# Packing the sample's columns in the feed-forward up products, with the convolution's cached positions in an SBUF staging row

**Profile.** The page is one execution under the profiler, slowest core; times in us unless marked ns, Lnnn a source line. Parts: engine busy times, 40 slices in busy tenths (PEclk is TensorE's granted clock), DMA queues, the critical chain, the costliest instruction groups (busy, mean ns, idle before and its releaser), DMA issues.

```text
span 1687.4 us, 32992 instructions; the slowest of 8 cores (1677.0 to 1687.4 us)
## 1 busy us (share of the span) xinstructions
PE 1561.7 (93%) x11572; PEld 991.3 (59%) x11572; DVE 1114.7 (66%) x2227; ACT 982.6 (58%) x1780; POOL 736.0 (44%) x1012
## 2 busy tenths in 40 slices
PE   1679999889999999999998899987899999999998
PEld 1346666656555555555565567665566666666665
DVE  0256666679963997479834566675897389748972
ACT  2566777555652666267743677846566266627750
POOL 3266575644430444035513757664444044404530
PEclk9879999999999999999998799998999999999999
DMA  9985652247853675448683222105496388638826
GB/s 176 192 149 101 126 103 51 33 72 132 139 106 52 107 132 95 80 71 144 114 157 69 46 39 39 27 9 93 85 167 111 69 167 145 105 69 172 139 62 138
DMA packets 59808, 172.26 MB, mean 102 GB/s; under 512 B 13040, under 2 KB 22768, under 8 KB 59136
## 3 DMA queue, kind: packets, MB, share of 16 engines
q0 software_dynamic: 44768, 146.00, 51.8%
q1 hardware_dynamic: 14880, 24.14, 5.3%
HBM read 301.47 MB, written 11.49 MB: 185 GB/s over the span
## 4 chain that ended last, share of the span: by engine, by line
PE 79%; DVE 7%; DMA 5%; issue 3%; ACT 3%; POOL 2%; another core or an unknown queue 0%; DVEq 0%; ACTq 0%; POOLq 0%
PE ps_ring L610 25%; PE ps_pv L865 20%; PE ps_qkv L610 18%; PE ps_scores L610 13%; DMA sb_OV<-w_in 3%; DMA sb_OV<-w_ada 2%; DVE sb_OV L1250 1%; DVE sb_OV L1252 1%; PE ps_pv L767 1%; PE ps_scores L750 1%; DVE sb_OV L1219 1%; ACT sb_OV L973 1%; POOL sb_OV L1364 1%; PE ps_pv L610 1%; DVE sb_XT L1189 0%
## 5 line engine op out<-in xcount | busy, mean ns | idle before, releaser
L610 PE MATMUL ps_ring<-sb_OV 128*128 128x256 bf16 (+6 forms) x3560 | 510.0, 298 | 18.3 <-DVE sb_OV L1177 7.8
L610 PEld LDWEIGHTS ps_ring<-sb_OV 128*128 128x128 bf16 x3560 | 330.0, 99 | 176.2 <-issue 39.3
L610 PE MATMUL ps_qkv<-sb_OV 128*128 128x370 bf16 (+4 forms) x2080 | 371.5, 333 | 12.4 <-DMA sb_OV<-w_in 6.4
L1408 POOL TENSOR_TENSOR sb_OV<-sb_OV 128x390 bf16<-128x390 f32 (+1 forms) x196 | 193.6, 988 | 270.5 <-ACT sb_OV L1054 152.2
L865 PE MATMUL ps_pv<-sb_OV 128*128 128x390 bf16 (+3 forms) x1920 | 311.1, 321 | 0.0
L610 PEld LDWEIGHTS ps_qkv<-sb_OV 128*128 128x128 bf16 x2080 | 205.2, 100 | 160.9 <-issue 35.0
L865 PEld LDWEIGHTS ps_pv<-sb_OV 128*128 128x128 bf16 x1920 | 187.6, 98 | 116.2
L610 PE MATMUL ps_scores<-sb_OV 128*128 128x370 bf16 (+2 forms) x1408 | 242.9, 326 | 5.1 <-DVE sb_OV L1252 5.1
L610 PEld LDWEIGHTS ps_scores<-sb_OV 128*128 128x128 bf16 x1408 | 137.5, 98 | 95.4 <-issue 7.0
L1261 DVE SCALAR_TENSOR_TENSOR sb_XT<-ps_pv,sb_MOD,sb_XT 128x390 f32<-128x390 f32 (+1 forms) x80 | 48.9, 611 | 185.1 <-PE ps_pv L865 185.1
L1049 ACT ACTIVATE sb_OV<-ps_qkv,sb_small 128x368 f32<-128x368 f32 (+2 forms) x184 | 121.5, 665 | 84.4 <-PE ps_qkv L610 82.9
(11 more groups left out here) (141 smaller groups left out, 1817.9 us busy)
## 6 DMA issues: line engine op xcount, KB each, us to landing
sb_OV<-w_ffn_in POOLq DMA_DIRECT2D x132, 512.0 KB, 6.9
sb_OV<-w_ffn_out POOLq DMA_DIRECT2D x48, 704.0 KB, 7.8
sb_OV<-w_ada POOLq DMA_DIRECT2D x48, 512.0 KB, 9.6
sb_XT<-xT SPq DMA_DIRECT2D x7, 1024.0 KB, 8.6
yT<-sb_XT SPq DMA_DIRECT2D x2, 2944.0 KB, 18.4
sb_OV<-w_in POOLq DMA_DIRECT2D x8, 512.0 KB, 7.0
sb_OV<-w_out POOLq DMA_DIRECT2D x2, 2048.0 KB, 19.4
sb_XT<-xT POOLq DMA_DIRECT2D x3, 1024.0 KB, 33.6
```

The source lines that it names most:

```text
L610: ins = e.matmul(out, a, b, start=i == 0, stop=i == len(pairs) - 1)
L1408: e.tensor_tensor(act_row(A, f, B), as_row(conv[0][i][:, 0:B.OW], f, B), as_row(conv[1][i][:, 0:B.OW], f, B), ALU.mult).then_inc(*POOL_ACT ...
```

**Timings so far.**

- median of 3 runs: 1693.14 us
- profiled execution, its own time: 1688.9 us
- its span on the slowest core (core 7): 1687.4 us
- spans of the 8 cores: 1677.0 to 1687.4 us
- TensorE busy: 1561.7 us, 93%
- VectorE busy: 1114.7 us, 66%
- ScalarE busy: 982.6 us, 58%
- GpSimd busy: 736.0 us, 44%
- busy in 780 to 830 us (last pass, layer 0): TensorE 50.00, VectorE 45.12, ScalarE 37.97, GpSimd 24.88 us
- the same, 1550 to 1580 us (last pass, layer 1): TensorE 30.00, VectorE 27.59, ScalarE 23.35, GpSimd 16.39 us
- duration of the tap operation of L1250, min/median/max: 590 / 606 to 608 / 626 ns
- sub-tile widths, layer 0: 390, 390, 390, 390, 390, 228 + sample
- sub-tile widths, layer 1: 368 five times, 208 + sample

**Task.**

```python
h = _rmsnorm(x, p['g_ffn']) * (1 + sc_f) + sh_f
hu = h @ p['w_ffn_in']                                # 1024 -> 2*2816
ext = jnp.concatenate([conv_prev.astype(hu.dtype), hu], axis=1)   # 2 cached rows ahead
conv = p['conv_b'] + sum(p['conv_w'][j] * ext[:, j:j + t] for j in range(CONV_W))
gate, up = jnp.split(conv, 2, axis=-1)
x = x + g_f * ((jax.nn.silu(gate) * up) @ p['w_ffn_out'])
return x, k, v, vg, ext[:, -(CONV_W - 1):]
```

**Change tried.** The sample's 128 positions stand side by side in the up product (128 columns in place of 160). The positions of a layer are divided anew: widths are 386, 384, 384, 384, 384, 256 + sample in layer 0, and 364, 364, 362, 362, 362, 234 + sample in layer 1. ScalarE copies the cached rows and the sample's up product into a staging row in SBUF of 16 x 10 values (one for each half); the copy of the two last positions for the output reads PSUM as before. In a sample step VectorE adds each tap in two operations, one on the prompt's columns from PSUM and one on the sample's from the staging row. GpSimd's product of a sample step is one operation in place of two.

```diff
--- before.py
+++ after.py
@@ -99,7 +99,7 @@
 
     def __init__(self, s, t0, W, samp, c0):
         self.s, self.t0, self.W, self.samp, self.c0 = s, t0, W, samp, c0
-        self.OW = W + (160 if samp else 0)
+        self.OW = W + (128 if samp else 0)
         self.N = self.OW + 2
         self.AW = W + (128 if samp else 0)
         self.XW = W + (128 if samp else 0)
@@ -147,9 +147,9 @@
 
 def ffn_passes(l):
     t0 = 254 if l == 0 else 384
-    total = NPT - t0 + 160
+    total = NPT - t0 + 128
     widths = [2 * (total // 12 + (1 if 2 * i < total % 12 else 0)) for i in range(6)]
-    widths[5] -= 160
+    widths[5] -= 128
     out = []
     for p in range(3):
         out.append(Pass(l, p, t0, widths[2 * p:2 * p + 2], p == 2))
@@ -492,13 +492,14 @@
 
         cb = Carver()
         WG = [cb.take([8, 256], BF16) for _ in range(NWG)]
-        hF = cb.take([8, 784], BF16)
+        hF = cb.take([8, 776], BF16)
         hsave = cb.take([8, 2], BF16)
         tmpF = [cb.take([2, 392], F32) for _ in range(2)]
         rstdF = cb.take([392], F32)
-        conv = [[cb.take([390], F32) for _ in range(NCV)] for _ in range(2)]
+        conv = [[cb.take([386], F32) for _ in range(NCV)] for _ in range(2)]
         ccS = cb.take([44, 32], F32)
         cvs = cb.take([44, 34], F32)
+        stage = [cb.take([16, 10], F32) for _ in range(2)]
         assert cb.off <= at_vr
         cb.off = at_wout
         at_act = cb.raw((NF * 780 - NROW * 390) * 2)
@@ -1042,10 +1043,11 @@
                             if f == 0 and half == 0:
                                 e.wait_ge(*CC_IN.at(l))
 
-                            rows = ps[:, B.W + 2:B.W + 162].rearrange("p (s t) -> p s t", t=10)
-                            e.activation(rows[:, :, 0:2], ccS[:, j, :].rearrange("p (s r) -> p s r", r=2), AF.Copy).then_inc(*ACT_CC.up((l, v, half, "in")))
-                            e.activation(cvs[:, j, :].rearrange("p (s r) -> p s r", r=2), ps[:, B.W:B.W + 170].rearrange("p (s t) -> p s t", t=10)[:, :, 0:2],
-                                         AF.Copy)._wait_ge(*ACT_CC.at((l, v, half, "in"))).then_inc(*ACT_CC.up((l, v, half)))
+                            if f > 0:
+                                e.wait_ge(*DVE_CONV.at((A.n, v - 2, half, 0)))
+                            e.activation(stage[half][:, :, 0:2], ccS[:, j, :].rearrange("p (s r) -> p s r", r=2), AF.Copy).then_inc(*ACT_CC.up((l, v, half, "in")))
+                            e.activation(stage[half][:, :, 2:10], by_seq(ps[:, B.W + 2:B.N]), AF.Copy).then_inc(*ACT_CC.up((l, v, half, "row")))
+                            e.activation(cvs[:, j, :].rearrange("p (s r) -> p s r", r=2), by_seq(ps[:, B.W:B.W + 136])[:, :, 0:2], AF.Copy).then_inc(*ACT_CC.up((l, v, half)))
                         e.activation(conv[half][t % NCV][:, 0:B.OW], ps[:, 2:B.N], AF.Identity, bias=conv_bT[:, l, j:j + 1], scale=conv_wT[:, l, 2, j:j + 1]).then_inc(
                             *ACT_CONV.up((A.n, v, half)))
                 elif kind == "act":
@@ -1221,13 +1223,10 @@
                     if w > pw:
                         for i in range(2):
                             k, ts = 2 * j + i, by_seq(t[:, i, pw:w])
-                            rows = hF[:, k, c + pw:c + pw + 160].rearrange("p (s t) -> p s t", t=10)[:, :, 2:10]
+                            rows = by_seq(hF[:, k, c + pw:c + w])
                             e.tensor_tensor(ts, ts, mod_col(l, 32 + k, True), ALU.mult)._wait_ge(*DVE_NORM.at((A.n, q, j))).then_inc(*DVE_NORM.up((A.n, "s", j, i)))
                             ins = e.tensor_tensor(rows, ts, mod_col(l, 24 + k, True), ALU.add)._wait_ge(*DVE_NORM.at((A.n, "s", j, i)))
                         ins.then_inc(*DVE_NORM.up((A.n, "s", j)))
-                    if w > pw and j == 3:
-                        gaps = hF[:, :, c + pw:c + pw + 160].rearrange("p k (s t) -> p k s t", t=10)[:, :, :, 0:2]
-                        e.memset(gaps, 0.0).then_inc(*DVE_NORM.up((A.n, "gaps")))
                 elif kind == "front":
                     e.tensor_copy(hF[:, :, 0:2], hsave[:, :, :])._wait_ge(*PE_UP.at(((l, X.p - 1), 2 * NF - 1, 1))).then_inc(*DVE_HALO.up((X.n, "front")))
                 elif kind == "edge":
@@ -1238,7 +1237,7 @@
                     A, c = X, X.W0 + X.W1
                     e.wait_ge(*hf_ready(A, 1, 3))
                     if A.last:
-                        e.wait_ge(*DVE_NORM.at((A.n, "gaps")))
+                        e.wait_ge(*DVE_NORM.at((A.n, "s", 3)))
                     e.tensor_copy(hsave[:, :, :], hF[:, :, c:c + 2])._wait_ge(*DVE_HALO.at((A.n, "front"))).then_inc(*DVE_HALO.up((A.n, "save"), 1))
                     e.wait_ge(*DVE_HALO.at((A.n, "save")))
                     e.tensor_copy(edge, hsave[:, 0, :]).then_inc(*DVE_HALO.up((A.n, "h")))
@@ -1246,11 +1245,17 @@
                     A, v, f, B = X, arg, arg // 2, X.subs[arg % 2]
                     for half in range(2):
                         j = half * NF + f
-                        dst, ps = conv[half][A.turn(v) % NCV][:, 0:B.OW], up_bank(A, v, half)
-                        e.scalar_tensor_tensor(dst, ps[:, 1:B.N - 1], conv_wT[:, l, 1, j:j + 1], dst, ALU.mult, ALU.add)._wait_ge(
-                            *ACT_CONV.at((A.n, v, half))).then_inc(*DVE_CONV.up((A.n, v, half, 1)))
-                        e.scalar_tensor_tensor(dst, ps[:, 0:B.N - 2], conv_wT[:, l, 0, j:j + 1], dst, ALU.mult, ALU.add)._wait_ge(
-                            *DVE_CONV.at((A.n, v, half, 1))).then_inc(*DVE_CONV.up((A.n, v, half, 0)))
+                        dst, ps = conv[half][A.turn(v) % NCV][:, 0:B.W], up_bank(A, v, half)
+                        w0, w1 = (conv_wT[:, l, i, j:j + 1] for i in range(2))
+                        e.scalar_tensor_tensor(dst, ps[:, 1:B.W + 1], w1, dst, ALU.mult, ALU.add)._wait_ge(*ACT_CONV.at((A.n, v, half))).then_inc(*DVE_CONV.up((A.n, v, half, 1)))
+                        if B.samp:
+                            row = by_seq(conv[half][A.turn(v) % NCV][:, B.W:B.OW])
+                            e.scalar_tensor_tensor(row, stage[half][:, :, 1:9], w1, row, ALU.mult, ALU.add).then_inc(*DVE_CONV.up((A.n, v, half, "s")))
+                            e.scalar_tensor_tensor(dst, ps[:, 0:B.W], w0, dst, ALU.mult, ALU.add)._wait_ge(*DVE_CONV.at((A.n, v, half, 1))).then_inc(*DVE_CONV.up((A.n, v, half, "p")))
+                            e.scalar_tensor_tensor(row, stage[half][:, :, 0:8], w0, row, ALU.mult, ALU.add)._wait_ge(
+                                *DVE_CONV.at((A.n, v, half, "s"))).then_inc(*DVE_CONV.up((A.n, v, half, 0)))
+                        else:
+                            e.scalar_tensor_tensor(dst, ps[:, 0:B.W], w0, dst, ALU.mult, ALU.add)._wait_ge(*DVE_CONV.at((A.n, v, half, 1))).then_inc(*DVE_CONV.up((A.n, v, half, 0)))
                 elif kind == "dn":
                     A, m = X, arg
                     for B in A.subs:
@@ -1399,13 +1404,7 @@
                     e.wait_ge(*DVE_CONV.at((A.n, v, 1, 0)))
                     i = A.turn(v) % NCV
                     e.wait_ge(*ACT_SILU.at((A.n, v)))
-                    if B.samp:
-                        row = act_row(A, f, B)
-                        s0, s1 = (conv[h][i][:, B.W + 2:B.W + 162].rearrange("p (s t) -> p s t", t=10)[:, :, 0:8] for h in range(2))
-                        e.tensor_tensor(by_seq(row[:, B.W:B.AW]), s0, s1, ALU.mult).then_inc(*POOL_ACT.up((A.n, v, "s")))
-                        e.tensor_tensor(row[:, 0:B.W], conv[0][i][:, 0:B.W], conv[1][i][:, 0:B.W], ALU.mult).then_inc(*POOL_ACT.up((A.n, v)))
-                    else:
-                        e.tensor_tensor(act_row(A, f, B), as_row(conv[0][i][:, 0:B.OW], f, B), as_row(conv[1][i][:, 0:B.OW], f, B), ALU.mult).then_inc(*POOL_ACT.up((A.n, v)))
+                    e.tensor_tensor(act_row(A, f, B), as_row(conv[0][i][:, 0:B.OW], f, B), as_row(conv[1][i][:, 0:B.OW], f, B), ALU.mult).then_inc(*POOL_ACT.up((A.n, v)))
 
 
         @block.sync
```

**Predicted.** The prediction took TensorE to bound the up steps of passes 0 and 1, and VectorE those of the last pass. 15 us added less 6 saved gave +9, less slack +7: 1700 us, range 1683 to 1715.

**Outcome.** Run time went up by 0.54%.

The changed kernel takes 1701.07 us (median of 6 runs, 1698.79 to 1705.62), the kernel before 1694.3 us (median of 6, 1689.83 to 1695.4): a ratio of 1.0054, 95% interval 1.0041 to 1.0067, or about 9 us slower; the two medians alone lie 6.8 us apart. Medians here are over all executions and ratios over the undisturbed ones alone (in a few executions of the experiments the four cores of a die ran slower, at a lower granted clock), so a ratio is not exactly the quotient of two medians. The profiled execution has a span of 1697.2 us on its slowest core, core 2, at a granted TensorE clock of 0.974, as on core 7 before.

What follows compares the result with a forecast made beforehand.

Steps and rivals of the forecast that it cites:

- TensorE saves about 5.8 us in the up products of passes 0 and 1: Up products, passes 0 and 1: 22 and 20 fewer columns over 352 matmuls save 3.3 + 3.0 us, some 0.5 not binding.
- About 0.6 us of standing a pair, from one meeting with GpSimd's product: Last pass, sample step: VectorE's first staging-row operation waits beside GpSimd's 1.02 us operation, about 0.6 us a pair.
- Pairs of 5.6 and 5.4 us for VectorE: Last pass, layers 0 and 1: VectorE needs this per pair of up steps, 0.3 and 0.4 us over before.
- +15 us in the last pass's up steps, less 2 us that slack absorbs: Last pass: VectorE's excess over 22 pairs a layer adds 15 us; three bank pairs' slack lowers the total from +9 to +7.
- Nothing further at the end of the pass: End of the last pass, before the down product: the predicted sum held no term for a wait there.
- The down products were left out of the sum: Down products of all passes: the prediction counted column changes only in the up products and gave these no term.
- ScalarE fits: Last pass: ScalarE, at 76% and with three small copies added, was claimed to keep up, at no cost in the sum.
- The other side: Last pass: row operations slip past GpSimd's product, TensorE stays the limit, 9 us less, 1684 us; faster by over 0.3%: 0.28.

**Why the prediction was right.**

**The main cause.** The kernel is slower because, in the last pass, VectorE's new operations on the staging row take both data operands from SBUF, and as a rule the first of them in each sample step stands until GpSimd's product of the step before is over: 1.04 us beside a product of 1.00 us, 0.34 us elsewhere. VectorE then needs 5.67 us for a pair of up steps in layer 0 and 5.47 in layer 1, where TensorE alone would need 5.23 and about 4.93. One such meeting came in 21 of the 22 pairs of each layer. With the same four operations reading PSUM in place of the staging row the kernel took 1679.35 us, a ratio to the kernel before of 0.9933 in place of 1.0054; with their operands kept and only their order changed, so that they come after the prompt's four, it took 1679.35 us as well; with GpSimd's product halved in the plain steps of that pass from the fifth hidden chunk on, the long operation shrank by the same 0.41 us as the product and the kernel took 1682.99 us (0.9959). On core 7 the four stages with the sample grew by 17.6 us in all, and the others, whose sub-tiles are narrower, shrank by 9.4 us.

The Trainium skill, SBUF — State Buffer, section "Who interferes with whom", says that a VectorE instruction with two SBUF inputs contends with a GpSimd instruction that reads SBUF; the page's section "Summary: rules for kernel authors" adds that the second one to issue stands until the first is through. The trace agrees for the order GpSimd first: up to 1.15 us with both operands in SBUF, at most 0.343 us where one is in PSUM. For the other order there is only a hint: with the staging row last, a product that began at 726.62 us, while VectorE worked on the staging row until 726.98, took 1.22 us in place of 1.00.

**The direction and the size held.** The forecast was 1700 us and +7 us; measured were 1701.07 us and a ratio of 1.0054, or +9 us (+6.8 us by the medians). The mechanism was foreseen; that the size came so close is in part luck, as errors of several us in the last pass nearly cancel. The sum behind it, step by step:

- *TensorE saves about 5.8 us in the up products of passes 0 and 1.* This held where it can be read alone: the up stages of pass 1 became 1.8 us shorter in each layer, at 12 columns and 352 matmuls each. Pass 0's share, an estimate of 2.6 us at the same price for its 10 and 8 columns, is hidden in stages with attention that scatter by more than that.
- *About 0.6 us of standing a pair, from one meeting with GpSimd's product.* It held in place and cause; it measured 0.70 us (1.04 less 0.34). It came from the kernel before: an addition of two SBUF operands had taken 0.29 us as a rule and once 1.08 us, and over 500 convolution operations with an operand in PSUM none over 0.626 us. At the place in the timeline that the forecast pointed to, VectorE's operation reads PSUM and overlaps the product freely, so it shows no standing. The one long addition stands elsewhere; it began 0.03 us after a product and ended 0.15 us after it:

```profile
1192.67 0.96 POOL L1408 TENSOR_TENSOR sb_XT<-sb_OV 128x368 bf16<-128x368 f32 x1 [3.49 <-DVE sb_OV L1252]
1192.70 1.08 DVE L1197 TENSOR_TENSOR sb_XT<-sb_XT,sb_OV 128x128 f32<-128x128 f32 x1
```

- *Pairs of 5.6 and 5.4 us for VectorE.* Measured 5.67 and 5.47 us. The forecast's own terms, 4.9 and 4.7 us without standing and 0.6 us of it, add up to 5.5 and 5.3 only, which would have given about 11 us over the 22 pairs of each layer and not 15; it named nothing for the other 0.1 us. Measured are 4.97 us without the standing in layer 0 (5.67 less 0.70). The slot of a 128-column operation was taken at 0.21 us, from an addition; the staging-row ones take 0.26.
- *+15 us in the last pass's up steps, less 2 us that slack absorbs.* This is the term that was mis-sized. 22 pairs at 0.37 and 0.45 us over the pace before are 18 us, and the two up stages grew by 10.1 us only (4.2 and 5.9): three pairs of banks let VectorE fall behind for many steps, and in layer 0 TensorE first waited 47 us into the stage. The slack took 8 us, not 2.
- *Nothing further at the end of the pass.* The sum had no term for it, and this step failed. Slack of this kind is a loan: the down product needs all products, and TensorE waited there 2.04 and 1.80 us for the rows that VectorE and GpSimd were behind with.
- *The down products were left out of the sum.* They are neutral in all, but not by stage. The new widths took 3.0 us from those of passes 0 and 1 (0.8, 0.9, 0.6 and 0.7), and the last pass's carry 22 and 20 columns more, 176 matmuls each, an estimate of 3.1 us at 0.417 ns a column.
- *ScalarE fits.* This held: with 84 of its 88 copies of the sample's columns left out, the kernel took 1699.94 us, a ratio of 1.0063 with an interval that holds 1.0054, and the stages of the last pass stayed within 0.3 us of the changed kernel's.

Three errors lie in the last pass: the steps cost 3 us more than forecast and the wait at the seam 4 us more, and the slack absorbed 6 us more. They have opposite signs, and so the total came closer than its terms.

**The other side was real as well.** The forecast named, as the way to a faster kernel, that the operations on the staging row slip past GpSimd's product, TensorE stays the limit, and 9 us are gained. The kernel that only moves those operations behind the prompt's four gains 0.67% (interval 0.46 to 0.89%), 11 us.

**What to carry to other kernels.**

When a copy moves an operand from PSUM to SBUF, look at the other operand of the operation that reads it. If that one lies in SBUF too, the operation can last as long as GpSimd's instruction beside it, as here; its median does not show this, its maximum does. Put such operations where GpSimd is idle, behind ones that read PSUM; here the order alone was worth 1.2% of the time. When an engine just off the limit gets more work, price what it falls behind twice: what the buffers absorb, and what the next stage that needs everything waits for.

**What the runs showed beside that.**

- The standing is counted as busy time of VectorE. It was busy for 29.61 of 30 us in the changed kernel and for 28.57 of 30 us (800 to 830 us) with the operands in PSUM, with the same list of operations and TensorE running faster. A busy share of 99% was not all work.
- A margin of under 2% was enough here. With the operations on the staging row behind the prompt's four, VectorE is busy for 29.48 and 29.57 of 30 us, and TensorE still has no gap (windows of that kernel, 800 to 830 and 1590 to 1620 us; the columns are length, then TensorE, its weight loads, VectorE, ScalarE, GpSimd, the granted clock, the DMA share and GB/s):

```profile
800.00:830.00 30.00, 30.00 (x186) 17.95 (x185) 29.48 (x69) 24.76 (x72) 13.88 (x17) 1.00 0.62 106
1590.00:1620.00 30.00, 30.00 (x197) 19.01 (x196) 29.57 (x74) 24.20 (x71) 12.70 (x15) 1.00 0.29 58
```

- A 128-column operation took 341 ns from PSUM and 342 from SBUF at the median: in this kernel the operand in SBUF made VectorE's operation no faster.
